# Rotated keys scaled by four ScalarE activations, beside new list orders

### What does this kernel compute?

```python
def reference(x, ...):                       # x (1, 2048, 1024), float32
    h = rmsnorm(x, g_pre_mix)
    qa, ka, va, qb, kb, vb = split(h @ w_in)
    ka = axial_rope(rmsnorm(ka, k_norm_a))   # per head of 64; 2 key heads, 8 query heads
    qa = axial_rope(rmsnorm(qa, q_norm_a))
    out_a = global_attention(qa, ka, va)     # all 2048 keys
    out_b = window_attention(qb, kb, vb)     # |i - j| <= 128, bias and sink
    x = x + rmsnorm(concat(out_a, out_b) @ w_o, g_post_mix)
    u = relu(rmsnorm(x, g_pre_ffn) @ w_ffn_up)
    return x + rmsnorm((u * u) @ w_ffn_down, g_post_ffn)
```

### What was edited?

For the five chunks before the last, VectorE only adds the two rotary products, and ScalarE scales the sum by the root of each head, in four activations that write the rotated keys twice. The sixth chunk keeps the VectorE multiply. The lists of VectorE, TensorE and ScalarE change in a few places: the sixth maximum ahead of the rotary products of its slot, a low part of the window's weights (`window["low"]`) behind them, values and maxima in another order in the tail, and a few items of the projection's own list. The wait of the last rotary products goes from the kept values to the squares.

```diff
--- before.py
+++ after.py
@@ -273,6 +273,7 @@
     rows_arrived = [s(f"x_rows_in{t}") for t in range(OT)]
     head_squared, head_var_made, head_rstd_made = s("head_squared"), s("head_var_made"), s("head_rstd_made")
     v_hi_made, unit_taken, rot_made, heads_scaled, products_added = s("v_hi_made"), s("unit_taken"), s("rot_made"), s("heads_scaled"), s("products_made")
+    keys_added = s("keys_added")
     turned, turned_hi, turned_lo = s("turned"), s("turned_hi"), s("turned_lo")
     own_tables_in, own_tables_made, tables_in, tables_made = s("own_tables_in"), s("own_tables_made"), s("tables_in"), s("tables_made")
     q_tables_in, q_tables_made, consts_in = s("q_tables_in"), s("q_tables_made"), k["consts_in"]
@@ -405,9 +406,26 @@
             last = nc.gpsimd.tensor_tensor(table[:, 0:OT], table[:, 0:OT], spread(gains[:, 0, e].unsqueeze(1), [P, OT, HD]), ALU.mult)
         last.then_inc(q_tables_made, 1)
 
+    def chunk_keys_scaled(p):
+        return CHUNK_POST <= p < len(POSTS) - 2
+
+    def scale_chunk_keys(act, p):
+
+        act.wait_ge(keys_added, p - CHUNK_POST + 1)
+        act.wait_ge(head_rstd_made, norm_number(p))
+        at_least(act, turned, p - 1)
+        to = rot[:, p % 2].rearrange("p (i e c) -> p i e c", e=2, c=HD)
+        for i in range(OT * NG):
+            value = plain[:, i * HD:(i + 1) * HD].unsqueeze(1)
+            last = nc.scalar.activation(to[:, i], spread(value, [P, 2, HD]), ACT.Copy, scale=head_rstd[:, i:i + 1])
+        last.then_inc(rot_made, 1)
+
     def add_and_scale(eng, on, p):
 
         eng.wait_ge(products_added, norm_number(p) - (0 if p < CHUNK_POST else Q_POSTS))
+        if chunk_keys_scaled(p):
+            on.tensor_tensor(plain, plain, swapped, ALU.add).then_inc(keys_added, 1)
+            return
         on.tensor_tensor(plain, plain, swapped, ALU.add)
         eng.wait_ge(head_rstd_made, norm_number(p))
         at_least(eng, turned, p - 1)
@@ -476,6 +494,8 @@
     def keep_values(act, n):
         act.wait_ge(unit_done, n + 1)
         act.wait_ge(rstd_made, chunk_of(n) + 1)
+        if n == UNITS - 1:
+            act.wait_ge(products_added, norm_number(len(POSTS) - 1) - Q_POSTS)
         for value, to, tile in values(n):
             last = nc.scalar.activation(to[:, :, HD:2 * HD], value.rearrange("p (g c) -> p g c", c=HD), ACT.Copy, scale=rstd[:, tile:tile + 1])
         last.then_inc(v_hi_made, 1)
@@ -518,7 +538,10 @@
     def turned_products(dve, p):
 
         n = POSTS[p][1]
-        dve.wait_ge(v_hi_made, n + 1 if n < U_QA else n - 1)
+        if n < UNITS - 1:
+            dve.wait_ge(v_hi_made, n + 1 if n < U_QA else n - 1)
+        else:
+            dve.wait_ge(head_squared, norm_number(p) - (Q_POSTS - 1))
         dve.wait_ge(*((own_tables_made, 1) if n < WIDE else (tables_made, chunk_of(n) - 1)))
         at = rows(n)
         for t in range(OT):
@@ -534,6 +557,8 @@
                                 ALU.mult).then_inc(products_added, 1)
 
     def low_values(dve, n):
+        if n == UNITS - 1:
+            dve.wait_ge(v_hi_made, n - 1)
         for value, to, tile in values(n):
             last = nc.vector.scalar_tensor_tensor(out=to[:, :, 0:HD], in0=value.rearrange("p (g c) -> p g c", c=HD), scalar=rstd[:, tile:tile + 1],
                                                   in1=to[:, :, HD:2 * HD].bitcast(F32), op0=ALU.mult, op1=ALU.subtract)
@@ -593,16 +618,16 @@
         low_turned(dve, 1)
         turned_products(dve, 3)
         low(dve, 11)
-        low_values(dve, U_AROUND)
         add_and_scale(dve, nc.vector, 3)
         low_turned(dve, 2)
         low(dve, 12)
         low(dve, 13)
+        low_values(dve, U_AROUND)
         query_means(dve)
         low(dve, 14)
+        low_turned(dve, 3)
+        low(dve, 15)
         query_products(dve)
-        low(dve, 15)
-        low_turned(dve, 3)
         rotate_queries(dve, 4)
         low(dve, 16)
         rotate_queries(dve, 5)
@@ -932,6 +957,8 @@
     LAST = OT * NG - 1
     LAST_POST = len(POSTS) - 1
     SOON = (2, 4)
+    AHEAD = 5
+    LAST_AT = FIRST_AT[AHEAD] + 1
     SCORES_LATER = [(0, 1) if n == LAST else (0, 2) for n in range(OT * NG)]
 
     def x_piece(u):
@@ -1018,6 +1045,8 @@
                     window["exponentials"](act, n, (z - at) // 2 - 1)
                 if z == at + 5:
                     window["sink_exponential"](act, n)
+            if q == 1 and u > 0 and proj["chunk_keys_scaled"](CHUNK_POST + u - 1):
+                proj["scale_chunk_keys"](act, CHUNK_POST + u - 1)
             if q == 3 and u > 0:
                 proj["keep_turned"](act, CHUNK_POST + u - 1)
             for n, at in enumerate(BLOCK_AT):
@@ -1032,10 +1061,10 @@
             if q in (1, 2) and u > 1 and x_piece(u) is not None:
                 high(act, x_piece(u) + q - 1)
         proj["square_heads"](act, LAST_POST)
-        proj["keep_values"](act, UNITS - 1)
         window["exponentials"](act, LAST, 1)
         window["keep_o"](act, LAST - 1)
         window["high"](act, LAST, 0)
+        proj["keep_values"](act, UNITS - 1)
         proj["keep_turned"](act, LAST_POST)
         world["copy_queries"](act, 0)
         window["high"](act, LAST, 1)
@@ -1052,9 +1081,12 @@
                 proj["rotate_queries"](dve, QA_POST + 3)
                 proj["low_turned"](dve, QA_POST + 2)
             if z in (1, 2):
-                low(dve, x_piece(0) + z - 1)
+                if z == 1:
+                    low(dve, x_piece(0))
                 for p in range(QA_POST + 1 + 2 * z, QA_POST + 3 + 2 * z):
                     proj["low_turned"](dve, p)
+                if z == 2:
+                    low(dve, x_piece(0) + 1)
             if z == 3:
                 proj["low_turned"](dve, QB_POST + 3)
             for n in range(LAST - 1):
@@ -1067,11 +1099,13 @@
                             window["bias_and_max"](dve, n, h)
             for n, at in enumerate(BLOCK_AT):
                 for j in range(3 if n >= LAST - 1 else 2):
-                    if z == at + 5 + j and (n, j) != (0, 1):
+                    if z == at + 5 + j and (n, j) != (0, 1) and z != LAST_AT:
                         window["low"](dve, n, j)
             for i, at in enumerate(FIRST_AT):
-                if z == at + (i > 1) and i not in SOON:
+                if z == at + (i > 1) and i not in SOON and i != AHEAD:
                     world["reduce_first"](dve, i)
+            if z == FIRST_AT[AHEAD]:
+                world["reduce_first"](dve, AHEAD)
             if z == FIRST_AT[0]:
                 low(dve, x_piece(u) + 1)
             if q == 0 and u > 0:
@@ -1079,6 +1113,8 @@
                 proj["low_values"](dve, WIDE + u - 1)
             if q == 1 and u > 0:
                 proj["chunk_post_on_vector"](dve, CHUNK_POST + u - 1)
+            if z == LAST_AT:
+                window["low"](dve, LAST - 1, 1)
             for n, at in enumerate(BLOCK_AT):
                 if z == at + 10:
                     window["finish"](dve, n)
@@ -1092,14 +1128,14 @@
             if q >= 2 and u > 0 and x_piece(u) is not None and z != FIRST_AT[0]:
                 low(dve, x_piece(u) + q - 2)
         proj["turned_products"](dve, LAST_POST)
+        proj["chunk_post_on_vector"](dve, LAST_POST)
         world["reduce_first"](dve, FIRSTS - 2)
-        proj["chunk_post_on_vector"](dve, LAST_POST)
+        window["low"](dve, LAST, 0)
         proj["low_values"](dve, UNITS - 1)
+        proj["low_turned"](dve, LAST_POST)
+        world["reduce_first"](dve, FIRSTS - 1)
+        world["reduce"](dve, 1, 0)
         window["finish"](dve, LAST - 1)
-        window["low"](dve, LAST, 0)
-        world["reduce"](dve, 1, 0)
-        world["reduce_first"](dve, FIRSTS - 1)
-        proj["low_turned"](dve, LAST_POST)
         for j in range(1, 3):
             window["low"](dve, LAST, j)
         world["reduce"](dve, 1, 1)
@@ -1138,15 +1174,15 @@
         world["multiply_first"](pe, FIRSTS - 2)
         window["turn_probs"](pe, LAST, 0)
         window["fold_o"](pe, LAST - 1)
+        proj["turn"](pe, LAST_POST)
         window["turn_probs"](pe, LAST, 1)
-        proj["turn"](pe, LAST_POST)
+        world["multiply_first"](pe, FIRSTS - 1)
+        window["turn_probs"](pe, LAST, 2)
         world["max_products"](pe, 1, 0)
-        world["multiply_first"](pe, FIRSTS - 1)
+        world["turn_first_max"](pe)
+        world["scores"](pe, 0, 0)
         window["weigh"](pe, LAST, 0)
-        window["turn_probs"](pe, LAST, 2)
-        world["turn_first_max"](pe)
         window["weigh"](pe, LAST, 1)
-        world["scores"](pe, 0, 0)
         world["max_products"](pe, 1, 1)
         window["weigh"](pe, LAST, 2)
         world["scores"](pe, 0, 1)
```

(2 more changed lines are left out.)

### Where does the old version spend its time?

The page is one execution under the profiler, slowest core; times in us unless marked ns, Lnnn a source line. Parts: engine busy times, 40 slices in busy tenths (PEclk is TensorE's granted clock), DMA queues, the critical chain, the costliest instruction groups (busy, mean ns, idle before and its releaser), DMA issues.

```text
span 439.2 us, 6344 instructions; the slowest of 8 cores (435.3 to 439.2 us)
## 1 busy us (share of the span) xinstructions
PE 420.4 (96%) x2223; PEld 351.2 (80%) x2223; DVE 323.1 (74%) x491; ACT 266.3 (61%) x424; POOL 120.8 (28%) x114
## 2 busy tenths in 40 slices
PE   7999988999988999999999999999999999999994
PEld 7878778888965767778878898888888888888873
DVE  1745987999988988986459876777677766666634
ACT  4657667976746868888864555544654544444421
POOL 2031451544431878889860100000000000000000
PEclk9999999999999999999999999999999999999998
DMA  6997496679200040201025427673656665555202
GB/s 210 294 284 256 146 260 244 221 268 296 70 34 0 1 143 1 99 1 48 1 96 193 143 94 243 196 236 120 206 202 201 231 216 178 188 189 187 97 0 96
DMA packets 23900, 67.94 MB, mean 155 GB/s; under 512 B 4244, under 2 KB 6165, under 8 KB 23870
## 3 DMA queue, kind: packets, MB, share of 16 engines
q1 hardware_dynamic: 23632, 67.47, 46.7%
q10 hardware_dynamic: 238, 0.07, 0.1%
HBM read 66.47 MB, written 1.06 MB: 154 GB/s over the span
## 4 chain that ended last, share of the span: by engine, by line
PE 70%; issue 8%; DVE 8%; ACT 4%; DMA 4%; POOL 3%; DVEq 2%; SPq 1%; POOLq 1%; ACTq 0%
PE ps L1839 14%; PE ps L116 9%; PE ps L118 9%; PE ps L117 9%; PE ps L1840 7%; PE ps L1382 3%; PE ps L1472 3%; PE ps L1482 3%; PE ps L1383 3%; PE ps L685 3%; DMA sb_raw<-in_x_chunks 2%; PE ps L1361 2%; DMA sb_ring_landing<-in_w_in 1%; PE ps L665 1%; DVE sb_part_max L1342 1%
## 5 line engine op out<-in xcount | busy, mean ns | idle before, releaser
L241 DVE TENSOR_TENSOR sb_ring<-sb_raw,sb_ring 128x1024 fp32r<-128x1024 f32 x80 | 95.3, 1221 | 20.2 <-ACT sb_ring L226 19.8
L1839 PE MATMUL ps<-sb_kt,sb_ring 128*128 128x512 f32 (+1 forms) x280 | 93.0, 382 | 0.0
L226 ACT ACTIVATE sb_ring<-sb_raw 128x1024 fp32r<-128x1024 f32 x84 | 85.0, 1047 | 4.7 <-DMA sb_raw<-in_x_chunks 3.0
L1840 PE MATMUL ps<-sb_kt,sb_ring 128*128 128x256 f32 (+1 forms) x280 | 75.7, 270 | 0.0
L1839 PEld LDWEIGHTS ps<-sb_kt,sb_ring 128*128 128x128 f32 x280 | 52.5, 187 | 9.8
L1840 PEld LDWEIGHTS ps<-sb_kt,sb_ring 128*128 128x128 f32 x280 | 53.0, 189 | 1.3
L1735 POOL TENSOR_TENSOR sb_m_rstd<-sb_m_var,sb_half 128x1 f32<-128x1 f32 x2 | 1.1, 548 | 181.7 <-DVE sb_m_var L1815 181.7
L116 PE MATMUL ps<-sb_ring,sb_act_t 128*128 128x512 f32 x128 | 50.7, 396 | 0.4 <-DVE sb_act_t L1772 0.4
L117 PE MATMUL ps<-sb_ring,sb_act_t 128*128 128x512 f32 x128 | 50.6, 395 | 0.0
L118 PE MATMUL ps<-sb_ring,sb_act_t 128*128 128x512 f32 x128 | 50.6, 395 | 0.0
L1263 POOL TENSOR_TENSOR sb_arena<-sb_arena,sb_ring 128x1024 f32<-128x1024 f32 x20 | 47.8, 2392 | 6.9 <-ACT sb_ring L1287 4.5
(11 more groups left out here) (197 smaller groups left out, 892.4 us busy)
## 6 DMA issues: line engine op xcount, KB each, us to landing
sb_raw<-in_w_up SPq DMA_DIRECT2D x32, 512.0 KB, 3.4
sb_raw<-in_w_down SPq DMA_DIRECT2D x32, 512.0 KB, 4.4
sb_arena<-in_x_rows SPq DMA_DIRECT2D x16, 512.0 KB, 7.2
sb_raw<-in_x_chunks SPq DMA_DIRECT2D x12, 512.0 KB, 7.1
sb_raw<-in_w_o SPq DMA_DIRECT2D x8, 512.0 KB, 3.5
sb_raw<-in_w_in SPq DMA_DIRECT2D x5, 512.0 KB, 7.5
sb_ring_landing<-in_w_in SPq DMA_DIRECT2D x4, 512.0 KB, 9.5
sb_ring_landing<-in_x_chunks SPq DMA_DIRECT2D x4, 512.0 KB, 12.0
```

Of the source, the lines that this page charges most:

```text
L226: nc.scalar.activation(hi, value, ACT.Copy).then_inc(hi_made, 1)
L241: nc.vector.tensor_tensor(lo, value, hi.bitcast(F32), ALU.subtract).then_inc(lo_made, 1)
L1839: nc.tensor.matmul(product(m)[:, :, tokens], ring[:, slot, 0, w], h_t[:, :, kk, tokens], start=kk == 0, stop=False)
L1840: done = nc.tensor.matmul(product(m)[:, 0, tokens], ring[:, slot, 1, w], h_t[:, 0, kk, tokens], start=False, stop=kk == KT - 1)
```

### How long did it take before?

| | before |
|---|---|
| time, median of 2 runs | 444.58 us (440.5 and 448.66) |
| the profiled execution's own time | 440.94 us |
| its span, slowest core | 439.2 us (cores 435.3 to 439.2) |
| TensorE busy | 420.4 us, 96% |
| VectorE busy | 323.1 us, 74% |
| ScalarE busy | 266.3 us, 61% |
| GpSimd busy | 120.8 us, 28% |

### Faster or slower?

The kernel now needs 1.4% more time.

The changed kernel is slower: its median is 447.95 us (445.95 to 455.47, 11 runs) against 444.1 us (439.95 to 448.99, 10 runs). The ratio of the comparable runs is 1.0139, 95% interval 1.0095 to 1.0182. By that measure the change took the core span from 437.0 us (86 cores; these ran beside the first four experiments and not beside the changed kernel, and 36 cores beside the last two experiments gave 436.8 us) to 443.3 us (89 cores), +6.3 us.

The account below looks back on a forecast made before the run. TensorE was taken to bound the kernel, so only its waits could shrink: -1.7 - 0.8 + 0.4 + 0.3 = -1.8 us, from 440.9 to 439.2 us; predicted 439.3 us, range 436.8 to 445.0.

Parts of the forecast that it names:

- TensorE bounds the kernel, so only its waits can change.: Between 60 and 120 us TensorE is busy 56.5 of 60 us; no lasting work leaves it, so only waits shrink.
- The price of the activations, 1.2 to 1.5 us a chunk.: ScalarE's four activations of 128 elements take 1.2 to 1.5 us per chunk, against 0.8 us for VectorE's multiply.
- Most of this is hidden. I put it at 0.3 us lost.: Rotated keys come 0.5 to 0.7 us later per chunk, mostly hidden before TensorE's turn of them; 0.3 us lost.
- The orders, -1.7 - 0.8 + 0.4 us.: Sixth maximum's wait at 121.7 us goes, -1.7; eighth maximum's wait at the end, -0.8; later root and turn, +0.4 us.
- The 0.8 us at the end: Gain of 0.8 us from the 1.0 us wait for the eighth maximum, taken ahead of two VectorE items.
- The other side.: ScalarE stalls for sum and root in five chunks, TensorE waits about 1 us more per chunk: 444 us; slower, chance 0.03.

Follow-up runs that it names:

- the first four experiments: Scaling on ScalarE alone, core span 442.2 us; list orders alone, 438.8; whole change with values early, 441.8; change with VectorE scaling and values early, 436.5.
- the last two experiments: Kernel before with ScalarE only waiting for sum and root, core span 438.4 us; kernel before with ScalarE scaling behind the piece, 438.9 us.

### Why was the prediction wrong?

The forecast was 439.3 us (436.8 to 445.0) from the 440.9 us of the profiled execution; the measured ratio is 1.0139 [1.0095, 1.0182], median 447.95 us. The sum itself comes to 439.1 us (440.94 less 1.8), where the prediction wrote 439.2 and then 439.3. The outcome, 1.4% slower, lies within the 2% to which 0.95 was given, but the forecast had the sign wrong. The main cause is the scaling put on ScalarE ahead of the next piece of x: with that alone, and no list moved, the median span of single cores rose from 437.0 to 442.2 us, 5.2 of the 6.3 us that the whole change costs by that measure, and with the same activations behind the piece it rose by 2.1 us only.

- *TensorE bounds the kernel, so only its waits can change.* Right for the larger part. TensorE has the same 2223 matmuls; it is 4.8 us longer idle, but also 2.1 us longer busy, in a span 6.9 us longer.
- *The price of the activations, 1.2 to 1.5 us a chunk.* Right: four took 1.28 us. The Trainium skill, page "VectorE: DVE Perf Modes", section "The TRN2 errata — SBUF-src ops pay a fixed extra latency per instruction", gives ScalarE from SBUF 224 cycles and one per element at 1.2 GHz; by that, an estimate for four of 128 elements is 1.17 us, and the trace agrees within a tenth. The count of chunks was wrong, four and not five, which would have made the loss smaller, not larger.
- *"Most of this is hidden. I put it at 0.3 us lost."* This, the term for the scaling on ScalarE, is the step that failed; the term measured 5.2 us. I followed only the scaled keys, from the sum to TensorE's turn of them. With the scaling alone that direct wait is 1.7 us in the first two of the four chunks and nothing in the other two; before, these four turns waited 0.4 us for VectorE's scaling, so even this part is 1.3 us and not 0.3. I did not follow what stands behind the scaling in ScalarE's own list. In the third chunk ScalarE sat 0.87 us idle for the sum, worked 1.28 us, and the high parts of the next piece and of the window's attention weights came 2.1 us later; VectorE's low parts and the maximum after them came later with them, and the scores waited 2.0 us for that maximum where they had waited 0.4. With the scaling alone they waited 2.0 us too. A ScalarE list that only waits there, without activations, costs 1.6 us; the wait and the work together 5.2 us. The page "TensorE: Matmul & The Clock Gate" of the Trainium skill, section "Architectural detail: the array is 16× 32×32, not 1× 128×128", calls ScalarE's queue a strict first-in first-out; the trace agrees, with 4.2 us of idle time ahead of the scaling, while the piece behind it in the third chunk had run without a wait in the kernel before, 0.10 us after the start of the last item ahead of it.
- *The clock was left out.* On the slowest core of the changed kernel the clock falls twice from 2.4 GHz to 1.2 GHz for a few microseconds (mean granted clock 0.59 over 4 us from 52 us, 0.77 and 0.81 over 8 us from 112 us), each time right behind a 2 us wait of TensorE. An estimate of the loss from these rows is 0.41 of 4 us and 0.42 of 4 us, about 1.7 us each, 3.3 us on that core. Twelve matmuls of 256 columns took 2.65 us there, from 113.9 us on, in place of 1.6. Over all cores compared the mean clock went from 0.9972 to 0.9920, by the same estimate 2.3 us, while TensorE's waits between 40 and 150 us rose from 8.3 to 13.4 us, 5.1 us; the two together are 1.1 us over the 6.3 measured, which says how rough the split is. The clock belongs to the orders more than to the scaling: it is 0.9926 with the orders alone (2.0 us) and 0.9957 with the scaling alone (0.7 of its 5.2 us).
- *The orders, -1.7 - 0.8 + 0.4 us.* The scores' 1.7 us wait for the sixth maximum went, as said, and the 0.4 us that I expected its chunk's later turn to cost did not come: with all orders moved and VectorE scaling, that turn does not wait. But I never priced the values' low parts moved behind two pieces of weights on VectorE: the last query product waits for them, 2.1 to 2.5 us depending on the core, and going back on that move alone gained 1.5 us in the changed kernel (2.3 us where VectorE scales). The 0.8 us at the end did not come: the turn of the row of maxima waits 1.2 us in place of 1.0, and a new wait of 0.7 us stands behind it. With the scaling and the values put back, what was left of the orders ran at 0.9985 [0.9959, 1.0011] of before.
- *The other side.* The sentence on it named the right mechanism, ScalarE stalling in order and its pieces coming late at 1 us a chunk, with 444 us. It had no weight in the sum; its time lay inside the range, whose top of 445.0 us even the fastest execution of the changed kernel (445.95 us) passed. It was what happened with the scaling, at 1.3 us a chunk over four chunks, and the values and the clock came on top.

What stays open: no kernel ran the activations without the wait for the sum, so how the 3.6 us beyond the bare wait come from the work itself is read from the traces and not shown by a run; the split between waits and clock is an estimate; and what sets whether a given core's clock falls behind such a wait is not shown.

### What carries over to other kernels?

When work moves to an engine that takes its list in order, price the items that stand behind it there, up to the next engine that waits for one of them, not only the value that was moved. Put such work behind what is already ready: the same 16 activations cost 5.2 us ahead of the 1.04 us piece and 2.1 us behind it. In a stage that TensorE bounds, look for every reader of a moved item (here the next product's buffer, released by the values' low parts), and count a new wait of 2 us as possibly more than its length, since the clock may fall behind it, here by some 1.7 us of time.

### What did the runs show of the hardware?

The clock dips were the surprise, and they differ from core to core of one execution behind the same wait. In the profiled execution of the changed kernel all eight cores wait 2.1 to 2.5 us for the values' low parts, near 50 us: behind it the granted clock fell to between 0.57 and 0.66 over 4 us on five cores and stayed at 1.00 on three. All eight then wait 2.0 us for the fourth maximum, near 110 us: the clock fell on seven and stayed at 1.00 on core 0. The slowest core of the kernel before has a 1.7 us wait at 122 us (TensorE busy 2.3 of 4 us) and kept 1.00.

A shorter wait can come before a dip too. With the scaling alone, behind a 1.13 us wait at 93 us that had others ahead of it (TensorE busy 3.1 of 4 and 2.9 of 4 us), one core ran its next twelve 256-column matmuls 0.213 us apart, against 0.12 us at full clock. The Trainium skill, page "TensorE: Matmul & The Clock Gate", section "Wait — 56ns, not 53.3ns?", says that starts are N / 1.2 GHz apart at the low level: 213 ns for 256, as the trace has it.
